# A decoder layer with expert lookup: all engines enter their loops at unit 3 instead of unit 5, and eight query jobs move into unit 2

## The edit

`LOOP_FIRST` goes from 5 to 3 and the loops take 6 turns instead of 5. Unit 2 is worked in eight groups of two slots instead of four of four, and each group is followed on PE by the scores of the job before and the queries of one of the eight late jobs (heads 4 to 7 of both tiles). The spread of the second layer norm's rows follows behind unit 2. The list of slots ends with unit 2, whose last block goes to slot 3; from unit 3 on all 16 places turn in this order. DVE's code is the same, with the wait for all scores now ahead of unit 3, since its loop starts there.

```diff
--- before.py
+++ after.py
@@ -98,8 +98,7 @@
 
     start = [10, 11, 12, 13, 14, 15, 10, 11, 1, 4, 12, 13, 5, 14, 15, 10]
     grow = [11, 0, 1, 4, 12, 13, 5, 14, 15, 10, 11, 0, 1, 2, 4, 8]
-    ring = [13, 5, 14, 15, 10, 11, 0, 1, 2, 4, 8, 9, 12, 6, 7]
-    return start + grow + [9, 12, 6, 7] + 2 * ring + ring[:13] + [3]
+    return start + grow + [9, 12, 6, 7, 13, 5, 14, 15, 10, 11, 0, 1, 2, 4, 8, 3]
 
 
 def build_layer(nc, x, x_columns, positions, row_vectors, w_idx, w_q, w_in, ssm_norm_w,
@@ -111,11 +110,10 @@
     early = first_slots()
     EARLY_UNITS = len(early) // SLOTS
 
-    LOOP_FIRST, LOOP_TURNS = 5, 5
+    LOOP_FIRST, LOOP_TURNS = 3, 6
     assert LOOP_FIRST + 2 * LOOP_TURNS == UNITS - 1
 
-    LN2_UNIT = 4
-    LATE_QUERIES = {4 * 2 + 1 + n: (n % 2, 4 + n // 2) for n in range(2 * (PEER_HEADS - 4))}
+    LATE_QUERIES = [(n % 2, 4 + n // 2) for n in range(2 * (PEER_HEADS - 4))]
     turn = early[-SLOTS:]
     assert len(early) == EARLY_UNITS * SLOTS and sorted(turn) == list(range(SLOTS))
     ctx = ExitStack()
@@ -383,7 +381,7 @@
 
             sizes = (4, 4, 4, 4)
             if isinstance(u, int):
-                if u < 2:
+                if u < LOOP_FIRST:
                     sizes = (2,) * 8
                 elif u == UNITS - 1:
                     sizes = (2,) * 4 + (1,) * 8
@@ -392,9 +390,9 @@
 
         def groups_done(u, g):
 
-            if isinstance(u, int) and u < 2:
+            if isinstance(u, int) and u < LOOP_FIRST:
                 return 8 * u + g + 1
-            return 4 * u + 8 + g + 1
+            return 4 * u + 4 * LOOP_FIRST + g + 1
 
         def exp_gate(act, u):
 
@@ -929,18 +927,15 @@
             sum_group(1, 7)
             queries(1, 3)
             scores_of_keys(1, 2)
-            for u in range(2, LOOP_FIRST):
-                for g in range(4):
-                    now = LATE_QUERIES.get(4 * u + g)
-                    if now:
-                        queries(*now)
-                    if u == LN2_UNIT:
-                        spread_ln2(g)
-                    sum_group(u, g)
-                    if now:
-                        scores_of_keys(*now)
-                    elif (u, g) == (2, 0):
-                        scores_of_keys(1, 3)
+            before = (1, 3)
+            for g, now in enumerate(LATE_QUERIES):
+                sum_group(2, g)
+                scores_of_keys(*before)
+                queries(*now)
+                before = now
+            scores_of_keys(*before)
+            for part in range(4):
+                spread_ln2(part)
             add_residual(0)
             for n in range(2, PSUM_BANKS):
                 pe.wait_ge(bank_free[n], bank_uses[n])
@@ -1271,21 +1266,20 @@
             weigh_slots(1, 1, 7)
             take_queries(1, 2)
             take_scores(1, 1)
-            for u in range(2, LOOP_FIRST):
-                exp_gate(act, u + 1)
-                for g in range(4):
-                    weigh_slots(u, u % 2, g)
-                    if (u, g) == (2, 0):
-                        take_queries(1, 3)
-                        take_scores(1, 2)
-                    if (u, g) == (2, 1):
-                        take_scores(1, 3)
-                    if 4 * u + g - 1 in LATE_QUERIES:
-                        take_scores(*LATE_QUERIES[4 * u + g - 1])
-                    if 4 * u + g in LATE_QUERIES:
-                        take_queries(*LATE_QUERIES[4 * u + g])
-                    if u == LN2_UNIT:
-                        take_ln2(g)
+            exp_gate(act, 3)
+            weigh_slots(2, 0, 0)
+            take_queries(1, 3)
+            take_scores(1, 2)
+            before = (1, 3)
+            for g, now in enumerate(LATE_QUERIES):
+                if g + 1 < len(slot_groups(2)):
+                    weigh_slots(2, 0, g + 1)
+                take_scores(*before)
+                take_queries(*now)
+                before = now
+            take_scores(*before)
+            for part in range(4):
+                take_ln2(part)
             act.wait_ge(decay_masked, TILES)
             run(alpha_ident[:, :], ident[:, :], ACT.Copy, scale=ALPHA).then_inc(alpha_ready, 1)
             with act.Fori(0, LOOP_TURNS) as i:
```

## What the kernel has to compute

```python
def peer(h, wq, k1, k2, u, v):            # 256 tokens, width 1024
    q = (xt @ wq).reshape(ntok, PEER_HEADS, 2, PEER_HALF)       # 8 heads
    s1 = jnp.einsum('nhd,kd->nhk', q[:, :, 0], k1)
    s2 = jnp.einsum('nhd,kd->nhk', q[:, :, 1], k2)
    v1, i1 = lax.top_k(s1, PEER_SUB_TOPK)                       # 16 of 128, each side
    v2, i2 = lax.top_k(s2, PEER_SUB_TOPK)
    ...
    best, pos = lax.top_k(cand, PEER_TOPK)                      # 16 of 256 pairs
    eidx = jnp.take_along_axis(cidx, pos, axis=-1)
    gate = jax.nn.softmax(best, axis=-1)
    ...
        act = jax.nn.gelu(jnp.einsum('td,tkd->tk', xb, u[ib]), approximate=False) * gb
        return jnp.einsum('tk,tkd->td', act, v[ib])
```

## Baseline

| | |
|---|---|
| time, median of 3 runs | 775.52 us (775.05 to 776.58) |
| profiled execution | 774.77 us, span 773.0 us |
| PE, DVE, ACT, POOL busy | 72%, 71%, 59%, 36% of the span |
| data moved | 301.02 MB, of it 268.45 MB by the queue of the gathers |
| chain that ended last | DMA 51%, PE 24%, DVE 10%, issue 7%, ACT 5%, POOL 2% |
| gathers (L533, POOL) | 253, 1078 ns mean to issue one |
| dot product (L1741, DVE) | 256, 1224 ns mean |
| scaling (L1148, ACT) | 240, 1138 ns mean |

### Its profile

The page is one execution under the profiler, slowest core; times in us unless marked ns, Lnnn a source line. Parts: engine busy times, 40 slices in busy tenths (PEclk is TensorE's granted clock), DMA queues, the critical chain, the costliest instruction groups (busy, mean ns, idle before and its releaser), DMA issues.

```text
span 773.0 us, 10554 instructions
## 1 busy us (share of the span) xinstructions
PE 555.3 (72%) x3386; PEld 465.2 (60%) x3386; DVE 547.5 (71%) x1401; ACT 459.4 (59%) x822; POOL 281.4 (36%) x271
## 2 busy tenths in 40 slices
PE   8999999999998797766363746365555546555685
PEld 5486497877897696666363646354555546455541
DVE  1788479999965758594958585858576767667476
ACT  0235238878785757675665657474756566565653
POOL 0000014346534343525353434344444444444420
PEclk9999999999999898877776766876776776787799
DMA  8995049999999999999999999999999999999995
GB/s 309 387 394 223 27 145 386 425 419 421 421 416 422 419 421 420 422 419 421 421 422 423 422 421 422 422 421 422 421 424 422 422 421 422 423 421 422 421 422 223
DMA packets 50570, 301.02 MB, mean 389 GB/s; under 512 B 5316, under 2 KB 5988, under 8 KB 17128
## 3 DMA queue, kind: packets, MB, share of 16 engines
q0 software_dynamic: 37296, 268.45, 83.7%
q1 hardware_dynamic: 12056, 28.26, 9.8%
q10 hardware_dynamic: 1184, 3.88, 1.3%
HBM read 299.51 MB, written 1.06 MB: 389 GB/s over the span
## 4 chain that ended last, share of the span: by engine, by line
DMA 51%; PE 24%; DVE 10%; issue 7%; ACT 5%; POOL 2%; DVEq 0%; POOLq 0%; ACTq 0%
DMA arena<-in_expert_uv,expert 47%; PE bank L573 7%; PE bank L754 7%; DMA arena<-in_expert_uv,last_rows 3%; PE bank L698 3%; PE bank L717 2%; ACT arena L1148 2%; PE bank L597 2%; POOL arena L533 2%; ACT weight L1138 1%; PE bank L565 1%; DVE arena L1741 1%; DVE big L1424 1%; DMA arena<-in_w_idx 1%; PE bank L666 1%
## 5 line engine op out<-in xcount | busy, mean ns | idle before, releaser
L754 PE MATMUL bank<-ident,arena 128*128 128x128 f32 x1920 | 301.2, 329 | 203.3 <-ACT arena L1148 202.5
L533 POOL DMA_INDIRECT arena<-in_expert_uv,expert x253 | 272.7, 1078 | 456.1 <-PE bank L754 235.1
L1741 DVE SCALAR_TENSOR_TENSOR arena<-x_sb,arena 128x1024 f32<-128x1024 f32 x256 | 306.9, 1224 | 155.6 <-DMA arena<-in_expert_uv,expert 151.9
L754 PEld LDWEIGHTS bank<-ident,arena 128*128 128x128 f32 x1920 | 282.0, 174 | 224.1 <-ACT arena L1148 220.4
L1148 ACT ACTIVATE arena<-arena,weight 128x1024 f32<-128x1024 f32 x240 | 257.0, 1138 | 2.2
L1133 ACT ACTIVATE gelu<-dots 128x4 f32<-128x4 f32 (+2 forms) x80 | 16.3, 204 | 202.7 <-DVE arena L1741 197.6
L1138 ACT ACTIVATE weight<-gelu,gate 128x1 f32<-128x1 f32 x256 | 56.4, 285 | 3.7
L573 PE MATMUL bank<-arena,x_t 128*128 128x512 f32 (+1 forms) x128 | 52.2, 559 | 1.2 <-DMA arena<-in_w_idx 0.9
L573 PEld LDWEIGHTS bank<-arena,x_t 128*128 128x128 f32 x128 | 24.1, 194 | 23.3 <-issue 20.0
L784 PE MATMUL bank<-arena,mid 128*128 128x512 f32 x58 | 27.0, 604 | 3.9 <-ACT mid L1145 2.8
L698 PE MATMUL bank<-arena,big 128*128 128x512 f32 x64 | 28.6, 594 | 0.0
(11 more groups left out here) (257 smaller groups left out, 572.6 us busy)
## 6 DMA issues: line engine op xcount, KB each, us to landing
arena<-in_w_in SPq DMA_DIRECT2D x5, 2048.0 KB, 21.0
arena<-in_w_out SPq DMA_DIRECT2D x2, 2048.0 KB, 19.2
arena<-in_expert_uv,expert POOLq DMA_INDIRECT x253
wq_homes<-in_peer_wq SPq DMA_DIRECT2D x2, 1024.0 KB, 20.2
mix<-in_peer_wq SPq DMA_DIRECT2D x2, 1024.0 KB, 14.0
x_sb<-in_w_q ACTq DMA_DIRECT2D x1, 1024.0 KB, 10.0
ln_gb<-in_w_q ACTq DMA_DIRECT2D x1, 1024.0 KB, 12.6
x_sb<-in_x SPq DMA_DIRECT2D x1, 1024.0 KB, 17.1
```

What stands on the lines that cost most here:

```text
L533: pool.indirect_dma_start(out=arena[:, slot * SLOT:(slot + 1) * SLOT], out_offset=None, in_=expert_uv, in_offset=bass.IndirectOffsetOnAxis ...
L754: last = mm(banks[2 * tile + k // 4][:, (k % 4) * P:(k % 4 + 1) * P], lhsT=arena[:, at + k * P:at + (k + 1) * P], rhs=ident[:, :], is_tran ...
L1741: ins = stt(rows, x_rows[:, bass.ds(tile * D_MODEL, D_MODEL)], 1.0, rows, ALU.mult, ALU.mult, accum_out=dots[:, parity, j:j + 1])
```

## Timing with the edit

The kernel now needs 1.2% more time.

The kernel after the change takes 784.27 us (median of 4 runs, 783.8 to 786.13) against 775.28 us (4 runs, 775.03 to 776.58): 9.0 us or 1.16% slower, ratio 1.0116, 95% interval 1.0104 to 1.0128. The predicted time was 781.0 us with a range of 777.5 to 786.0.

A forecast was written before the change was run, and what follows sets the result against it. The prediction took the kernel to be bound by the gathers (DMA share 1.01): 775.5 us if no gap arose, plus 5 us of empty DMA and 0.5 us for entering the loop, gave 781.0 us, range 777.5 to 786.0.

The forecast's parts named there:

- 5.0 of empty DMA queue: Between units 3 and 4: last block landed by 286.4, next lands near 294 instead of 288.9, 5 us of empty DMA.
- 0.5 for entering the loop: At unit 3, where the loops now start: entering the loop at this spot may add 0.5 us.
- Bound by the gathers, a gap is never won back: DMA queue around the change: share is 1.01 at 421 GB/s, so a gap there is never won back.
- A cycle on PE takes 5.77 us, the scores are complete at about 271: PE in unit 2: eight packed cycles of 5.77 us from 222.66 end at 268.8; last scores copied by about 271.
- Late slots alone do no harm: Unit 2's last slots come free near 266; their next blocks are wanted only near 281 to 286 us.
- Unit 3 frees its first slot at 288.6, and the issue follows: Start of unit 3: routing ends at 280, 7.1 us from first dot to transposes, 1.5 us more to the slot.
- The queue is empty at 286.4: DMA queue at the end of unit 3: its last block has landed by 286.4 us, nothing else in flight.
- 1.1 us to issue and 1 to 2 us of start-up: Next gather after the gap: 1.1 us to issue, start-up estimated at 1 to 2 us, besides at least 2.5 us transfer.

## Looking back

### Why the prediction was right in direction and 3.3 us short in size

The main cause of the 9.0 us is one wait. The kernel takes 784.27 us where it took 775.28. The change moves DVE's loop to unit 3, and DVE's wait for the scores of all heads stands ahead of that loop. With eight query jobs packed into unit 2, the last scores are there only at 271 us, so DVE, through with unit 2 at 248, stands still for 23.3 us. Unit 3's slots come free that much later, POOL issues no gather from 267.4 to 291.0 us, and the DMA queue, which bounds the kernel at a share of 1.01, is empty from 286 to 293. With DVE's loop alone put back to unit 5 the kernel took 777.75 us, 2.0 us over the kernel before on the same chip: 7.0 of the 9.0 us were gone. The other 2.0 us come from the same packing by way of ACT and PE, which work off queries, scores, the rows of the second norm and the residual before unit 3's first slot; with the last two query jobs cut to a quarter of their matmuls as well (a kernel that computes something else, with as many gathers), the time was 775.88 us against 775.52 us before.

The prediction had this mechanism, with 5.5 us of loss (5.0 of empty DMA queue and 0.5 for entering the loop) against the 9.0 measured. Two terms of its sum were too small, and it did not see the second path, by way of ACT and PE. The forecast did not suffer from that, since DVE was later still: PE stood idle for 6.1 us ahead of unit 3's first transposes.

Point by point:

- "Bound by the gathers, a gap is never won back": right. The missing DMA share adds up to 9.1 us, the medians differ by 9.0, and later windows show 1.01 or 1.02 up to 740 us. A page of the Trainium skill, "Perfetto Trace Analysis", section "Optimization Strategy", says to look for the gaps on the engine that bounds and to follow the semaphore that each waits on; followed here, that leads from the gap in the DMA queue to DVE's 23.3 us.
- "A cycle on PE takes 5.77 us, the scores are complete at about 271": right. In unit 2 PE did seven cycles from 222.71 to 263.30 us, 5.8 us each, and DVE began at 271.36.
- "Late slots alone do no harm": right. The last gathers of unit 3 were issued at 265 and 266.5 us, before the queue tapered. With the last query job run twice, which delays no slot of unit 2, the kernel took 3.75 us more; if late slots were the cause it would have added nothing.
- "Unit 3 frees its first slot at 288.6, and the issue follows": too early by 2.4 us, a mis-sized term; POOL issued at 291.02. DVE had the scores 0.4 us later than put. Routing up to the first dot took 9.67 us, not 9.04 (0.6 us), mainly since in the loop the scores are first copied, which puts 0.44 us ahead of the search. From the first transposes at 288.13 to the start of the issue it took 2.9 us, where 1.5 was put (1.4 us), about the time of one slot's transposes alone, a quarter of 6.08 us. The kernel before had a better size for it: the transposes of unit 3 began at 263.35 and POOL's next issue came 2.5 us later. Inside its loops it takes 2.9 us, as at the start of unit 5 (POOL's issue behind unit 3's first transposes, then PE's first transposes of unit 5 and POOL's issue behind them):

```profile
265.83 0.94 POOL L533 DMA_INDIRECT arena<-in_expert_uv,expert  x1 [9.61 <-PE bank L754]
```

```profile
344.82 9.92 PE L754 MATMUL bank<-ident,arena 128*128 128x128 f32 x64 [4.16 <-ACT arena L1148]
...
347.71 1.27 POOL L533 DMA_INDIRECT arena<-in_expert_uv,expert  x1 [7.95 <-PE bank L754]
```

The clock is not what parts 2.9 from 2.5 us. TensorE's granted clock was 0.50, the level of 1.2 GHz, from 285 to 291 us in the kernel after, from 262 to 268 us in the kernel before, and around its 344.82 us as well. What parts them goes with the loop; which instruction of the loop takes the 0.4 us is not shown.

- "The queue is empty at 286.4": as a moment about right, as the end of useful transfer too late by 2.1 us, the other mis-sized term. 286.4 was the landing of unit 3's last block in a full queue. In an emptying one the share was 0.70, 0.49 and 0.12 in the three microseconds from 283, worth 1.3 us at full rate, so by bytes the queue ended at 284.3. The Trainium skill, "DMA: Bandwidth & Descriptors", section "Why a DMA increments its semaphore by 16 and not by 1", says that the engines of a transfer finish independently and that the semaphore is full with the last of them. The taper of the share, a mean over the 16 engines, agrees.
- "1.1 us to issue and 1 to 2 us of start-up": right in sum. The issue began at 291.02 and data moved from 293.2 on, 2.2 us, where 2.1 to 3.1 had been put, 2.6 in the middle. The issue itself took 1.55 us and the rest 0.6.

So the gap forecast is 291.2 - 286.4 = 4.8 us (5 when rounded), the measured one 293.2 - 284.3 = 8.9 us and 0.2 more while the queue filled again. 2.4 us of the difference are the later issue, 2.1 us the earlier end, less 0.4 us of start-up. The guess of 0.5 us for entering the loop stood beside this gap; measured, the loop costs about 1.0 us, 0.6 in routing and 0.4 from transposes to issue, and both are part of the 2.4. The time lay inside the range, near its upper end.

### What to carry to other kernels

A wait that stands ahead of a loop because the loop can't hold it ("all scores are there") moves with the loop: before a loop is started earlier, look at when its wait ends, not at how long the work inside takes. In a kernel bound by DMA, compare the moment at which the first new transfer can be issued with the moment at which the queue drains, both read from rows at the same kind of event; where they are near, each microsecond there is one at the end, and it stays. When one such wait is taken away, look for the next engine that the same packing holds: here ACT and PE kept 2 of 9 us. And what code costs inside a loop is read from rows inside a loop, not from the same work written out.

### What the runs showed of the hardware

- The DMA queue took about 3 us to run out: 0.70, 0.49 and 0.12 of the 16 engines' time in the three microseconds before it was empty. With the last query job run twice it was 0.79, 0.59, 0.35 and 0.04, and with the last two cut short 0.91, 0.68, 0.43 and 0.10.
- From the start of a gather's issue into the empty queue to the first data it took 2.2 us in each of these three kernels (291.02 to 293.2, 292.84 to 295.0, 285.65 to 287.8), 1.55 us of it the issue itself. The Trainium skill, "DMA: Bandwidth & Descriptors", section "Specifications", gives about 1 us to the first byte on this path; here it is 2.2 us from the start of the issue and 0.6 us from its end.
- After the gap the queue was back at a share of 0.97 within 3 us. POOL issued its first four gathers 1.9 to 2.3 us apart (291.02, 292.87, 295.16, 297.45), less than the 2.5 us that 1 MB takes at 421 GB/s.
- From PE's first transposes of a unit to POOL's next issue it took 2.9 us inside a loop at a granted clock of 0.50 and 1.95 us at 1.00 (281.08 to 283.03, with DVE's loop back at unit 5). In the written-out code of the kernel before it was 2.5 us at 0.50 and 1.6 us at 1.00 (249.66 to 251.27).
